# Nine buffers for raw weight units and two for their rests, in place of eight and three

## The diff under test

It changes two numbers; all that is indexed by them follows: the rings of raw units and rests, the waits on them, and LO_BEFORE, which places a rest after the last step of the unit N_LO before. The buffers of both kinds are 128 x 2048 float32, so the memory taken is the same.

```diff
 UNIT = 2048
 TILE = 32
-N_RAW, N_HI, N_LO = 8, 4, 3
+N_RAW, N_HI, N_LO = 9, 4, 2
 AHEAD = 3
 H_SLOTS = 4
```

## What the kernel has to compute

```python
x += 0.5 * swiglu_ffn(rms_norm(x), ffn_w_in, ffn_w_out)        # D 1024, DFF 2816
x += concat(short_conv, multi_scale_pool)(rms_norm(x) @ mix_w_in) @ mix_w_out
x += cross_attend(rms_norm(x) @ wq, K, V of rms_norm(mem)) @ wo  # 4 heads, 256 memory rows
x += 0.5 * swiglu_ffn(rms_norm(x), ...)                        # second half step
# after both layers: a final rms_norm
```

## Baseline

| what | value |
|---|---|
| time, median of 3 (lowest to highest) | 648.56 us (647.8 to 674.69) |
| profiled execution: time, span of the slowest core | 652.83 us, 650.2 us |
| spans of the eight cores | 644.8 to 650.4 us |
| granted TensorE clock, mean of a core | 0.996 to 0.999 |
| busy: TensorE, VectorE, ScalarE | 617.2, 519.5, 472.5 us |
| DMA: moved, mean rate | 206.02 MB, 317 GB/s |
| DMA rate in most of 40 slices; lowest inside the run | 326 to 343 GB/s; 268 GB/s (slices 15 and 16) |
| raw unit, from issue to landing (median) | 17.5 us |
| issuing of loads held by a rest (L703), sum over the run | 475.0 us |

### One profiled run, no edit

One profiled execution on the slowest core, in us unless ns is written; L12 is line 12 of the kernel. 1 busy time (PEld: TensorE's weight loads), 2 busy tenths in 40 slices (PEclk: granted clock), 3 DMA queues, 4 the chain that ended last, 5 costly groups with the idle time before them and its releaser, 6 DMA issues.

```text
span 650.2 us, 10119 instructions; the slowest of 8 cores (644.8 to 650.4 us)
## 1 busy us (share of the span) xinstructions
PE 617.2 (95%) x2992; PEld 493.0 (76%) x2992; DVE 519.5 (80%) x474; ACT 472.5 (73%) x522; POOL 17.4 (3%) x36
## 2 busy tenths in 40 slices
PE   3998989989999999999999999999999999999996
PEld 2877878867787677888887788887788667788884
DVE  3679777878989578979788798887998838899885
ACT  4697766678868468867677887777787655877764
POOL 0000010000100000000000000000110000000000
PEclk9999998999999999999999999999999999999999
DMA  8999999999999988999999999999999999899980
GB/s 232 315 340 334 338 327 342 338 333 342 341 334 329 339 268 268 305 332 336 337 343 341 336 330 332 339 339 338 331 336 332 335 331 283 288 309 339 332 300 29
DMA packets 29987, 206.02 MB, mean 317 GB/s; under 512 B 3610, under 2 KB 3738, under 8 KB 5744
## 3 DMA queue, kind: packets, MB, share of 16 engines
q1 hardware_dynamic: 28176, 199.23, 92.0%
q0 software_dynamic: 1760, 6.14, 3.2%
HBM read 204.24 MB, written 1.12 MB: 316 GB/s over the span
## 4 chain that ended last, share of the span: by engine, by line
PE 62%; DMA 20%; DVE 6%; ACT 5%; issue 5%; ACTq 0%; SPq 0%; DVEq 0%
DMA raw<-in_weights 20%; PE psum L879 19%; PE psum L868 19%; PE psum L871 18%; DVE w_lo L703 4%; PE psum L887 3%; ACT w_hi L517 1%; DVE w_lo L708 1%; ACT w_hi L512 1%; PE psum L1035 1%; PE psum L1051 1%; ACT gated L580 1%; ACT L584 0%; DVE x L717 0%; DVE y_lo L708 0%
## 5 line engine op out<-in xcount | busy, mean ns | idle before, releaser
L703 DVE TENSOR_TENSOR w_lo<-raw,w_hi 128x2048 fp32r<-128x2048 f32 x172 | 389.7, 2284 | 10.9 <-ACT w_hi L517 4.9
L517 ACT ACTIVATE w_hi<-raw 128x2048 fp32r<-128x2048 f32 x172 | 326.6, 1917 | 63.8 <-DMA raw<-in_weights 45.1
L868 PE MATMUL psum<-w_hi,x_hi 128*128 128x512 f32 x448 | 179.7, 401 | 0.2 <-DVE x_lo L708 0.2
L871 PE MATMUL psum<-w_hi,x_lo 128*128 128x512 f32 x448 | 175.0, 391 | 0.0
L879 PE MATMUL psum<-w_lo,x_hi 128*128 128x512 f32 x448 | 120.4, 390 | 0.6 <-DVE w_lo L703 0.6
L868 PE MATMUL psum<-w_hi,y_hi 128*128 128x512 f32 x240 | 95.8, 399 | 7.2 <-DVE y_lo L708 5.4
L868 PEld LDWEIGHTS psum<-w_hi,x_hi 128*128 128x128 f32 x448 | 84.3, 188 | 19.2 <-issue 2.9
L879 PEld LDWEIGHTS psum<-w_lo,x_hi 128*128 128x128 f32 x448 | 83.8, 188 | 19.2 <-issue 1.6
L871 PEld LDWEIGHTS psum<-w_hi,x_lo 128*128 128x128 f32 x448 | 84.3, 188 | 16.0
L871 PE MATMUL psum<-w_hi,y_lo 128*128 128x512 f32 x240 | 94.1, 392 | 0.0
L879 PE MATMUL psum<-w_lo,y_hi 128*128 128x512 f32 x240 | 75.1, 394 | 2.4 <-DVE w_lo L703 2.4
(11 more groups left out here) (100 smaller groups left out, 372.0 us busy)
## 6 DMA issues: line engine op xcount, KB each, us to landing
raw<-in_weights SPq DMA_DIRECT2D x187, 1024.0 KB, 17.5
cache_t<-in_cache_k_t POOLq DMA_DIRECT2D x2, 1024.0 KB, 11.8
first<-in_cache_v POOLq DMA_DIRECT2D x2, 1024.0 KB, 20.6
raw<-in_weights SPq DMA_DIRECT2D x2, 512.0 KB, 8.6
first<-in_first SPq DMA_DIRECT2D x1, 512.0 KB, 10.1
pool_w<-in_pool_w POOLq DMA_DIRECT2D x2, 256.0 KB, 8.0
x<-in_x SPq DMA_DIRECT2D x1, 448.0 KB, 15.6
cache_t<-in_final_norm POOLq DMA_DIRECT2D x1, 448.0 KB, 10.1
```

The costliest lines, as they stand in the source:

```text
L517: last = act.activation(w_hi[:, i % N_HI, :], raw[:, i % N_RAW, :], ACT.Copy)
L703: last = dve.tensor_tensor(w_lo[:, i % N_LO, :], raw[:, i % N_RAW, :], w_hi[:, i % N_HI, :].bitcast(f32), ALU.subtract)
L868: pe.matmul(out, a_hi, hi[:, cols], start=first, stop=False)
L871: inst = pe.matmul(out, a_lo, hi[:, cols], start=False, stop=False)
```

## On the chip

Slower: a run takes 4.9% more time than it did.

The changed kernel takes 680.51 us (median of 4, lowest 679.39); the kernel before, run beside it, 648.9 us. The ratio is 1.0487 (95% interval 1.0471 to 1.0503): 4.9% slower, about 31.6 us. The forecast was 654 us, 645 to 669. In some runs the cores of one die were granted a lower clock and took longer, as in one of these four (737.81 us, with 0.81 to 0.85 on cores 4 to 7), so all ratios and comparisons are of the other runs.

A forecast was written before the change was run, and what follows sets the result against it. A near tie bounds the kernel: per three-unit feed-forward round, TensorE 8.5 us plus transposes, weights 9.25 us, VectorE 8.6 us. 648.6 us plus about 5 us of added waits over 44 rounds gave about 654 us, range 645 to 669.

The forecast's parts named there:

- TensorE's third pass seldom waits for a unit's rest: Feed-forward round: a rest may start when TensorE finishes the unit before the last, so the wide pass seldom waits.
- the rest has 4.7 us: Feed-forward round: time from a rest's earliest start until needed, 2.82 us plus two passes of the next unit (1.88 us).
- One rest, the product and the small rest take 3.15 us: Feed-forward round: VectorE's work set against the 4.7 us by which a unit's rest must be there.
- The feed-forward rounds of three units each: At 44 rounds, TensorE waits 0.1 to 0.15 us more for small rests and rests of units, about 5 us.
- the prefetch is not deepened: Weight loads: both ways, with everything full, they stand eleven units ahead of the unit TensorE has finished.
- the dips of the DMA around attention stay: Around attention: the DMA's dips remain as before, since the change does not deepen the prefetch; no size given.
- VectorE's wait for the gate falling on the chain: Feed-forward rounds: half the wait for ScalarE's gate is exposed, 44 x 0.45 us = 20 us, about 669 us; slower's chance 0.21.
- Its 0.91 us: Feed-forward round: VectorE's average wait for ScalarE's gate, until now hidden behind a rest.

## Afterwards

### Why the prediction was wrong

It said 654 us, with a range to 669, and gave slower by over 2% a chance of 0.21; the kernel took 680.51 us against 648.9, 4.9% slower. The main cause is where VectorE now makes three rests (a rest is the low part of a weight unit, which TensorE's third pass over that unit needs). The program places a rest one step after TensorE's last use of its buffer, and past the additions to x where they come there. With the buffer now taken from two units back and not three, 171 of the 188 rests stand later in VectorE's order. Three of them, those of the units of keys and values that fill the turns behind the first three feed-forward blocks, fell from before their unit to behind the additions to x and the small rest of x. There TensorE stands 3.3 us at each turn, and its clock falls to 1.2 GHz for some matmuls behind it.

By the trace the three turns cost 17.7 us of the 22.8 us by which one core's span grew, and 20.2 of 29.0 us on the slowest core; about 15 and 18 us of that lie in the filling units themselves. Two experiments give about half of the loss of 31.6 us. Putting just these three rests back ahead of the additions brought the ratio from 1.0487 to 1.0224: 17 us by the ratios, 12 us by the times, 11 to 14 us by the trace. Moving just them in the kernel before cost 2.0%, 13 us.

Point by point:

- The step that failed: that TensorE's third pass seldom waits for a unit's rest, since the rest has 4.7 us and "One rest, the product and the small rest take 3.15 us". The window was worked out for a gate-and-up unit of a feed-forward round and taken for the whole kernel. At the turns VectorE has other work ahead of the rest: two additions of 0.69 us that wait for TensorE's last output, a wait for ScalarE's high part of x (which takes 1.09 us), and the small rest of x (1.06 us). The rest of 2.73 us began 2.5 us after its unit did, and TensorE waited 3.3 us for it. Nor do the 4.7 us hold for an output unit: it asks for the first half of its rest 0.91 us after its start (442.55 and 443.46 us in the trace before), not after the 1.88 us of two passes, and at the last output unit of the second block TensorE waited 0.93 us.
- The feed-forward rounds of three units each, 44 times 0.1 to 0.15 us, about 5 us in all: the mechanism was right, as the small rest behind the rests does end just as TensorE arrives, but the sum was off both ways. A round measured 8.64 us where it had been 8.40, so 0.24 us; yet the four blocks together end 0.1 us later, since in two of them the delay took the place of waits for raw units.
- That the prefetch is not deepened is in keeping with the trace: issuing of loads stood behind a rest for 502.0 us, before for 475.0. That "the dips of the DMA around attention stay" was too mild: the lowest rate, but for the first and the last two of 40 slices, went from 268 to 206 GB/s, and the mean from 317 to 303.
- The way to slower that it named, VectorE's wait for the gate falling on the chain, about 669 us: that wait did rise, from 32.8 to 49.8 us, but the rounds in which it lies are 0.1 us later in all. Slower was right there, by another way than the one named. (Its 0.91 us are the mean of the 36 waits that the trace before shows, not of 44 rounds.)
- Nothing was set aside for the clock. The mean granted clock went from 0.996 to 0.999 on the cores to 0.98 to 0.99: where it fell behind a stand of 3.3 us, the filling unit was 4.9 to 6.4 us later, and where it did not, 3.5 us.

Neither part of the change is a mere bystander. With the old order kept, but for four units, and only the buffers changed, the kernel took 1.0426 times the time of the one before: there VectorE waited for a buffer ahead of the small rests of the projections, and the largest loss, 17.6 of 29.7 us on the slowest core, lay in projections and attention. With the late order and the old buffers it took 1.0382. So two buffers force a choice, to wait early in VectorE's order (4.3% slower) or to place the rests late (4.9%); late but for the three rests ahead of the additions was the cheapest tried (2.2%). What the ninth raw buffer is worth by itself was not tried. What is left with the three rests put back is seen in the trace as 2.2 us at each turn, 1.7 us at each pooling and some tenths a round; none of these was tested by itself.

### What to carry to other kernels

Where a buffer's count also sets the order in which an engine works, look for every place where the rule's answer crosses another step of that engine, not only for the place that repeats most: of the 171 rests that moved, three made about half of this loss by experiment, and two thirds of it in one core's trace. Work out the slack of a moved instruction from what will stand ahead of it there, waits on other engines included. And one more buffer in the ring ahead did not make good here for one less behind, as the engine between them does its work in order.

### What the runs showed of the hardware

A stand of TensorE of 3.29 us was followed by matmuls 0.43 us apart instead of 0.23 us, at a granted clock of 0.72 over the 3.7 us behind it; the unit of 5.54 us became one of 10.72 us, so this wait cost about one and a half times its length.

The same stand does not always bring the clock down. At the first turn of the changed kernel TensorE stood 3.31 us on core 1 and the matmuls behind it stayed 0.23 us apart, at a granted clock of 1.00; on core 3, after a stand as long, they were 0.43 us apart. At the first pooling a shorter stand, 1.93 us, brought the clock down on core 0 (matmuls 0.43 us apart behind it) and, at 1.92 us, not on core 3. So one kernel's loss at the same place differs between cores: the filling unit of the first turn was 3.5 us later on two cores and 5.0 to 6.4 us later on the other six.
